# Row norms taken from the transposed x instead of from loaded rows

## The chip, the cores and the metric

The kernel runs on all 8 cores of one Trainium2 chip, each with its own 256 tokens. The metric is device time in microseconds of the slowest core. Before the change, three runs gave 289.88, 290.87 and 290.88 us; the median is 290.87 us. The profiled execution is a fourth run of 291.28 us.

## The reference

One layer of a hybrid trunk over 2048 tokens of 1024 channels, all float32. In short:

```python
h = x * rsqrt(mean(x*x, axis=-1) + 1e-6) * norm_pre
xa, b, c, zA, q, k, v, zB, gA, gB = split(h @ w_in)
A  = (silu(zA) * b * conv3_causal(c * xa)) @ w_proj_a
Bb = (silu(zB) * sliding_window_attention_with_sinks(q, k, v)) @ w_proj_b
m  = sigmoid(gA) * A + sigmoid(gB) * Bb
x  = x + rms_norm(m @ w_out, norm_post)
```

The attention works in chunks of 64 tokens and sees its own chunk and the one before it, so each core also needs the 64 tokens ahead of its own (the halo). What the change touches is only the factor `rsqrt(mean(x*x))`, one number for each of the 320 tokens (256 own, 64 halo).

## The kernel before, in words

**Numbers in three parts.** Each matrix product is made of three TensorE (PE) matmuls: every operand is split into a high part (rounded to the fp32r type, written by ScalarE, ACT) and a low part (the rest, written by VectorE, DVE). So each weight piece (128 x 1024) goes DRAM -> `w_raw` (ring of 5) -> `w_hi` (`split_hi`, L572, ACT) -> `w_lo` (`split_lo`, L766, DVE), the last two in rings of 8. There are 88 pieces, loaded by the queue of SyncE (SP) one after the other; `load(p)` waits until the low part of piece p - 5 is made.

**Jobs.** The work is a list of jobs, each the product for one 128 x 256 (or 320) result in one PSUM bank: 24 matmuls, 8 steps of k with three each. Jobs 0 and 1 are v and k, 2 to 5 the first half of q, 6 to 9 of zb, 10 to 13 of xa, 14 to 17 of c, 18 to 21 of za, and so on. Jobs 2 to 5 need pieces 2 to 5, jobs 6 to 9 pieces 6 to 9, and so on; piece n of a chunk serves steps k = 2n and 2n + 1. Jobs 0 and 1, 2 to 5, and 6 and 7 run side by side (for each k, one step of every job); later ones run one after the other.

**The norm.** x comes transposed (channels on the partitions, 320 tokens as columns) in the five head loads (`stage`, L344), with the weights of v and k. It is multiplied by `norm_pre` but not by the row factor; the projections are linear, so the row factor (`rstd`) is applied when a bank is emptied ("drained"). For the row factor alone the kernel also loads x by rows (`x_rows`, two loads of 512 KB, L348) and the halo rows (256 KB, L349), after piece 4 and ahead of piece 5. ACT squares and sums each along the row (`x_norm`, L624), DVE adds the epsilon (`x_mean`, L853), GpSimd (POOL) takes the power -0.5 (L1051), and PE spreads the 320 numbers over all partitions (`norm_spread`, L479 and L484, 5 matmuls into bank 5), after step k = 5 of jobs 2 to 5. ACT copies the result out (L732) and makes four small forms of it (L630 to L633). The x rows are needed once more at the end, for the residual.

**Order.** Every engine walks the same list of jobs in program order and does beside job j what tables written out by hand say: `HI_BESIDE[j]` and `LO_BESIDE[j]` (which pieces are split), `DRAINED_BESIDE[j]` (whose bank DVE empties, `first_part`), `SPLIT_BESIDE[j]` (whose second handling follows: `act_part` on ACT in the same j, `second_part` on DVE in j + 1; for q this is the drain itself). An instruction that waits blocks all behind it on its engine.

**Banks.** Jobs 0 to 5 use banks 0, 1, 2, 3, 6, 7. Job 6 and later ones take banks 0 to 3 in turn, so job 6 needs job 0 drained, job 8 job 2, and job 10 job 6 again. Bank 4 is for transposes (v after job 6, L418), bank 5 for scores and the spread norm, 6 and 7 for scores and values. zb and the other channel-major jobs are drained in pairs with the second of the pair.

**Names of the steps below.** L875 drains a zb pair into `gates`, L663 takes its tanh on ACT, L930 multiplies. L644 and L914 write the high and low parts of the keys, L655 and L924 those of the queries, L709 and L1002 those of the turned v. L434 are the scores, L580 (ACT) and L774 (DVE) take them from PSUM. L883 drains a c pair, L828 and L832 are the convolution.

Of the kernel before, what the change touches and what calls it, by code (L numbers as in the profile page):

```python
# [56 lines left out]

ROWS_BEFORE = 5
# [83 lines left out]
FIRST_COUNTS = {1: (3, 1), 2: (1, 3, 0, 0)}  # L142
# [20 lines left out]
def build_program():  # L163
# [9 lines left out]
    x_halo = dram("x_halo", [HALO, D])  # L173
# [34 lines left out]
    def xt(k):  # L208
        begin = HEAD_PARTS[HEAD_PART[k]][0]
        at = KT + begin * (TH + KV) + (k - begin) * TH  # L210
        return stage[:, at:at + TH]
# [6 lines left out]
    def kv_split(ring, n):  # L218
# [13 lines left out]
    halo_rows = gates[0:HALO, :, :].rearrange("p k n -> p (k n)")  # L232
# [8 lines left out]
    x_sq, x_ms, x_rstd, half_rstd = (sb(n, [P, len(BLOCKS)]) for n in ("x_sq", "x_ms", "x_rstd", "half_rstd"))  # L241
# [15 lines left out]
    rows_loaded = [sem(f"rows_loaded{n}") for n in range(len(BLOCKS))]  # L257
    consts_loaded, gpost_loaded = map(sem, ("consts_loaded", "gpost_loaded"))
    pool_set, ident_ready, twin_ready, nsink_ready = map(sem, ("pool_set", "ident_ready", "twin_ready", "nsink_ready"))
    xsq_done, xms_ready, xrs_ready, rstd_spread, rstd_ready, rstd2_ready = map(  # L260
        sem, ("xsq_done", "xms_ready", "xrs_ready", "rstd_spread", "rstd_ready", "rstd2_ready"))
# [71 lines left out]
    with ctx, nc.Block() as block:  # L333

        @block.sync
        def _(sp):
# [26 lines left out]
        def _(pe):  # L363
# [31 lines left out]
            def channel_jobs(jobs, tokens, wide=WIDE):  # L395

                for k in range(KT):
# [4 lines left out]
                    if NORM_JOB in jobs and k == NORM_AFTER:  # L402
                        norm_spread()
# [18 lines left out]
            def scores(s):  # L422
# [5 lines left out]
                else:  # L428
                    pe.wait_ge(rstd2_ready, 1)
                    pe.wait_ge(*drained(EARLY - 1))  # L430
# [43 lines left out]

            def norm_spread():

                pe.wait_ge(xrs_ready, 1)
                for n, (begin, end) in enumerate(BLOCKS):
                    mm = nc.tensor.matmul(bank[:, SCORE_BANK, begin:end], x_rstd[:, n:n + 1].to_broadcast([P, P]),  # L479
# [3 lines left out]
                for n in range(2):  # L483
                    mm = nc.tensor.matmul(bank[:, SCORE_BANK, TH + n:TH + NC:2], twin[:, n, :], x_rstd[:, 0:NT],  # L484
# [7 lines left out]
            for j, (kind, tile, first, n) in enumerate(JOBS):  # L492
# [67 lines left out]
        def _(act):  # L560
# [566 lines left out]
```

## Time and profile before

| | us |
|---|---|
| three runs | 289.88, 290.87, 290.88 |
| profiled execution, device time | 291.28 |
| its span (slowest core, core 3) | 289.5 |
| the other cores' spans | 285.8 to 287.6 |
| PE busy, of the span | 277.6 (96%) |
| PE weight loads busy | 258.0 (89%) |
| DVE busy | 194.0 (67%) |
| ACT busy | 165.8 (57%) |

The span of a core goes from its first to its last instruction. The device time of the profiled execution is 1.78 us above the longest span. Unless a row says otherwise it is of core 3. Matmul rows have modelled ends: the distance between two starts is what counts, not the length written.

### The profile page before, as it was taken

How to read it: one execution, taken by the hardware profiler on the slowest of the kernel's cores; microseconds unless marked ns; L12 is line 12 of the kernel's file. 1: busy time of each engine (PE TensorE's matmuls, PEld its weight loads, DVE VectorE, ACT ScalarE, POOL GpSimd, SP SyncE). 2: the span in 40 equal slices, each digit the busy share in tenths (PEclk: the TensorE clock that was granted, in tenths of full speed). 3: DMA queues.
4: the chain of work that ended last, by engine and by line, in shares of the span. 5: the costliest groups of instructions: out<-in, count | busy, mean ns of one | idle time of the engine just before them, and what ended most of it. 6: DMA issues, size and time to landing. Idle time of an engine off the chain costs nothing.

```text
span 289.5 us, 5483 instructions; the slowest of 8 cores (285.8 to 289.5 us)
## 1 busy us (share of the span) xinstructions
PE 277.6 (96%) x1866; PEld 258.0 (89%) x1866; DVE 194.0 (67%) x274; ACT 165.8 (57%) x297; POOL 3.1 (1%) x12
## 2 busy tenths in 40 slices
PE   7697999999999999999999999999999999999992
PEld 7687999999999999999999988888888888888891
DVE  2642988869968867878787666594883574479142
ACT  4636967367556628739646779659753615526020
POOL 1001000000000000000000000000000000000000
PEclk9799999999999999999999999999999999999998
DMA  6998679957726652564845442655655538523021
GB/s 172 304 299 307 184 250 186 322 163 204 221 84 208 196 178 87 207 200 102 275 155 147 147 145 74 217 168 185 231 203 162 208 126 305 162 75 144 1 75 72
DMA packets 14651, 51.76 MB, mean 179 GB/s; under 512 B 1760, under 2 KB 1760, under 8 KB 14624
## 3 DMA queue, kind: packets, MB, share of 16 engines
q1 hardware_dynamic: 14480, 51.39, 56.2%
q8 instruction: 16, 0.26, 0.4%
q14 instruction: 11, 0.09, 0.1%
q10 hardware_dynamic: 144, 0.02, 0.0%
HBM read 50.35 MB, written 1.05 MB: 178 GB/s over the span
## 4 chain that ended last, share of the span: by engine, by line
PE 88%; DMA 6%; SPq 2%; ACT 1%; issue 0%; DVE 0%; POOL 0%; DVEq 0%; POOLq 0%; ACTq 0%
PE bank L368 84%; DMA x_rows<-x_own 6%; PE bank L434 1%; PE bank L446 1%; SPq L341 1%; SPq L344 1%; PE bank L471 1%; ACT gates L624 0%; ACT gate_b L624 0%; POOL x_rstd L1051 0%; PE bank L479 0%; DVE x_rows L1033 0%; SPq L348 0%; DVEq L333 0%; POOLq L333 0%
## 5 line engine op out<-in xcount | busy, mean ns | idle before, releaser
L766 DVE TENSOR_TENSOR w_lo<-w_raw,w_hi 128x1024 fp32r<-128x1024 f32 x88 | 105.7, 1220 | 32.4 <-ACT w_hi L572 32.2
L368 PE MATMUL bank<-h_hi,w_hi 128*128 128x258 f32 (+1 forms) x400 | 114.7, 287 | 2.7 <-DVE w_lo L761 2.2
L368 PE MATMUL bank<-h_lo,w_hi 128*128 128x258 f32 (+1 forms) x400 | 113.9, 285 | 0.0
L368 PE MATMUL bank<-h_hi,w_lo 128*128 128x258 f32 (+1 forms) x400 | 113.7, 284 | 0.0
L572 ACT ACTIVATE w_hi<-w_raw 128x1024 fp32r<-128x1024 f32 x88 | 88.6, 1050 | 16.8 <-PE bank L368 8.8
L368 PEld LDWEIGHTS bank<-h_hi,w_hi 128*128 128x128 f32 x400 | 76.0, 190 | 3.1 <-issue 3.1
L368 PEld LDWEIGHTS bank<-h_lo,w_hi 128*128 128x128 f32 x400 | 76.0, 190 | 0.0
L368 PEld LDWEIGHTS bank<-h_hi,w_lo 128*128 128x128 f32 x400 | 76.0, 190 | 0.0
L368 PE MATMUL bank<-w_hi,ua_hi 128*128 128x512 f32 (+1 forms) x72 | 26.7, 371 | 0.0
L368 PE MATMUL bank<-w_hi,ua_lo 128*128 128x512 f32 (+1 forms) x72 | 26.4, 366 | 0.0
L368 PE MATMUL bank<-w_lo,ua_hi 128*128 128x512 f32 (+1 forms) x72 | 26.3, 366 | 0.0
L586 ACT ACTIVATE probs<-probs,negm,q_scale 128x128 f32<-128x128 f32 x32 | 15.4, 484 | 17.3 <-DVE negm L788 17.3
L368 PE MATMUL bank<-w_hi,h_hi 128*128 128x512 f32 x64 | 25.1, 392 | 0.0
L368 PE MATMUL bank<-w_lo,h_hi 128*128 128x512 f32 x64 | 25.0, 390 | 0.0
L368 PE MATMUL bank<-w_hi,h_lo 128*128 128x512 f32 x64 | 25.0, 390 | 0.0
L368 PEld LDWEIGHTS bank<-w_hi,ua_hi 128*128 128x128 f32 x72 | 13.6, 189 | 2.3 <-issue 0.3
L368 PEld LDWEIGHTS bank<-w_hi,ua_lo 128*128 128x128 f32 x72 | 13.6, 189 | 2.3
L368 PEld LDWEIGHTS bank<-w_lo,ua_hi 128*128 128x128 f32 x72 | 13.6, 189 | 2.1
L368 PEld LDWEIGHTS bank<-w_hi,h_lo 128*128 128x128 f32 x64 | 12.0, 188 | 2.5
L368 PEld LDWEIGHTS bank<-w_hi,h_hi 128*128 128x128 f32 x64 | 12.0, 188 | 2.3
L368 PEld LDWEIGHTS bank<-w_lo,h_hi 128*128 128x128 f32 x64 | 12.0, 188 | 2.3
L674 ACT ACTIVATE gates<-bank,half_rstd 128x512 f32<-128x512 f32 x8 | 5.5, 681 | 13.7 <-PE bank L368 13.7
(103 smaller groups left out, 286.6 us busy)
## 6 DMA issues: line engine op xcount, KB each, us to landing
w_raw<-pieces SPq DMA_DIRECT2D x88, 512.0 KB, 4.6
stage<-head SPq DMA_DIRECT2D x3, 576.0 KB, 8.5
x_rows<-x_own SPq DMA_DIRECT2D x2, 512.0 KB, 17.4
out<-x_rows SPq DMA_DIRECT2D x4, 256.0 KB, 2.1
stage<-norm_post SPq DMA_DIRECT2D x1, 512.0 KB, 9.2
stage<-head SPq DMA_DIRECT2D x1, 292.0 KB, 3.2
stage<-head SPq DMA_DIRECT2D x1, 288.0 KB, 3.5
gates<-x_halo SPq DMA_DIRECT2D x1, 256.0 KB, 18.7
```

The lines of the kernel that those rows point to most:

```text
L341: sp.dma_start(w_raw[:, p % RAW, :], pieces[p]).then_inc(raw_loaded[p % RAW], 16)
L344: sp.dma_start(stage[:, HEAD_AT[n]:HEAD_AT[n + 1]], head[n]).then_inc(head_loaded[n], 16)
L368: mm = nc.tensor.matmul(dst, s, v, start=first and n == 0, stop=last and n == 2)
L434: mm = nc.tensor.matmul(scores_banks[:, c // 2, c % 2, :, :], queries[:, s % 4, c, :], keys[:, s % GROUPS, :, c * CHUNK:(c + 2) * CHUNK], ...
L446: mm = nc.tensor.transpose(bank[:, TURN_BANK, c * P:(c + 1) * P], probs[:, s % 2, c, :], ident[:, :])
L471: mm = nc.tensor.transpose(bank[:, TURN_BANK + n % 2, k * P:(k + 1) * P], merged[:, t, at:at + P], ident[:, :])
L572: A.activation(w_hi[:, p % RING, :], w_raw[:, p % RAW, :], ACT.Copy).then_inc(whi_ready, 1)
L586: A.activation(probs[:, s % 2, c, :], probs[:, s % 2, c, :], ACT.Exp, bias=negm[:, c:c + 1], scale=q_scale[:, c:c + 1], accum_out=esum[:, ...
L674: A.activation(tanh_wide[:, t, :], job_bank(j), ACT.Tanh, scale=half_rstd[:, t:t + 1]).then_inc(frees(j), 1)
L766: V.tensor_tensor(w_lo[:, p % RING, :], w_raw[:, p % RAW, :], f(w_hi[:, p % RING, :]), ALU.subtract).then_inc(wlo_ready, 1)
```

## The change

The row loads leave the start of the kernel. The sums of squares come from the transposed x that is there anyway: ACT squares it (5 instructions, each beside a weight split), DVE adds the eight tiles of 320 columns pairwise down to one (3 additions of 640 columns, one of 320), and PE sums over the partitions with three small matmuls (`row_means`) whose moving operand is two columns of -0.5. Two DVE instructions then make mean plus epsilon. The squares lie in `x_rows` and `gates`, which are free at that time. Row means come after jobs 6 and 7, the spread norm after job 8. Jobs 6 and 7 get banks 4 and 5, so that jobs 0 and 1 may hold theirs; banks 6 and 7 take the means and the spread norm. The draining of q, k, v and zb, the splits of the pieces 10 to 13, and the turning of v are moved to other jobs. The x rows are loaded behind pieces 24 and 32, the halo rows no more.

The diff, cut to its core (declarations, and the same bank renamed in `norm_forms`, left out):

```diff
-EARLY_BANKS = (0, 1, 2, 3, VALUE_BANK, VALUE_BANK + 1)
-EARLY = len(EARLY_BANKS)
-JOB_BANK = [EARLY_BANKS[j] if j < EARLY else (j - EARLY) % JOB_BANKS for j in range(len(JOBS))]
+EARLY_BANKS = (0, 1, 2, 3, VALUE_BANK, VALUE_BANK + 1, TURN_BANK, SCORE_BANK)
+EARLY = 6
+JOB_BANK = [EARLY_BANKS[j] if j < len(EARLY_BANKS) else (j - EARLY) % JOB_BANKS for j in range(len(JOBS))]
...
-NORM_JOB = 2
-DRAINED_BESIDE = {0: [], 1: [], NORM_JOB: [0, 1], NORM_JOB + 1: [2, 3]}
-DRAINED_BESIDE.update((j, [j]) for j in range(NORM_JOB + 2, len(JOBS)))
-SPLIT_BESIDE = {**DRAINED_BESIDE, NORM_JOB: [], NORM_JOB + 1: [3, 1], 5: [], 11: [11, 5]}
-NORM_AFTER = 5
-TURN_V_AFTER = EARLY
+NORM_JOB, NORM_AFTER = EARLY, EARLY + 2
+MEAN_JOB, MEAN_AFTER = EARLY, EARLY + 1
+SQUARES = HEAD_PARTS
+SQUARES_BESIDE = {2: (0, 1), 3: (2,), 4: (3,), 5: (4,)}
+SUMS_BESIDE = {4: (0,), 5: (1,), 6: (2, 3)}
+ROWS_AT = {24: 0, 32: 1}
+DRAINED_BESIDE = {j: [] for j in range(EARLY)}
+DRAINED_BESIDE.update((j, [j]) for j in range(EARLY, len(JOBS)))
+DRAINED_BESIDE[NORM_JOB] = [0, 1]
+SPLIT_BESIDE = {**DRAINED_BESIDE, NORM_JOB: [], 3: [3], 4: [5], 8: [1]}
+TURN_V_AFTER = 10
...
-FIRST_COUNTS = {1: (3, 1), 2: (1, 3, 0, 0)}
+FIRST_COUNTS = {1: (3, 1), 2: (1, 3, 0, 0), 3: (3, 1, 0, 0)}
+AHEAD = (1, 2)
...
-            beside[j - ahead * (chunk in FIRST_COUNTS)] += pieces[:n]
+            beside[j - ahead * (chunk in AHEAD)] += pieces[:n]
...
+    row_squares = x_rows[:, :, :].rearrange("p t d -> p (t d)")
+    last_squares = gates[:, :, :].rearrange("p k n -> p (k n)")
+    row_sums = row_squares[:, 0:TH]
+    def squares_of(k, n):
+        at = row_squares[:, k * TH:(k + n) * TH] if k < KT - 2 else last_squares[:, (k - KT + 2) * TH:(k - KT + 2 + n) * TH]
+        return at
...
-            for p in range(KV_PIECES, ROWS_BEFORE):
+            for p in range(KV_PIECES, NPIECES):
                 load(p)
-            for t in range(NT):
-                sp.dma_start(x_rows[:, t, :], x_own[t]).then_inc(rows_loaded[t], 16)
-            sp.dma_start(halo_rows, x_halo).then_inc(rows_loaded[NT], 16)
-            for p in range(ROWS_BEFORE, NPIECES):
-                load(p)
+                if p in ROWS_AT:
+                    t = ROWS_AT[p]
+                    sp.wait_ge(sums_added, 4)
+                    sp.wait_ge(means_done, 1)
+                    sp.dma_start(x_rows[:, t, :], x_own[t]).then_inc(rows_loaded[t], 16)
                 if p == 2 * RING:
                     sp.wait_ge(wlo_ready, KV_PIECES)
+                    sp.wait_ge(xsq_done, len(SQUARES))
...
-                    if NORM_JOB in jobs and k == NORM_AFTER:
-                        norm_spread()
...
                 pe.wait_ge(*drained(JOB["v", 0]))
+                pe.wait_ge(*drained(EARLY + 1))
...
+            def row_means():
+                pe.wait_ge(sums_added, 4)
+                pe.wait_ge(*drained(EARLY - 1))
+                for n, (begin, end) in enumerate(BLOCKS):
+                    mm = nc.tensor.matmul(bank[0:end - begin, VALUE_BANK + 1, 2 * n:2 * n + 2], row_sums[:, begin:end],
+                                          mhalf[:, 0:2], start=True, stop=True)
+                mm.then_inc(means_done, 1)
             def norm_spread():
                 pe.wait_ge(xrs_ready, 1)
+                pe.wait_ge(*drained(EARLY - 1))
...
+                if j == MEAN_AFTER:
+                    row_means()
+                if j == NORM_AFTER:
+                    norm_spread()
...
-            def x_norm():
-                for n, rows in enumerate([x_rows[:, t, :] for t in range(NT)] + [halo_rows]):
-                    act.wait_ge(rows_loaded[n], 16)
-                    squared = y[:, n, :] if n < NT else halo_rows
-                    i_ = A.activation(squared, rows, ACT.Square, scale=D ** -0.5,
-                                      accum_out=x_sq[0:rows.shape[0], n:n + 1])
-                i_.then_inc(xsq_done, 1)
+            def x_squares(n):
+                k, end = SQUARES[n]
+                A.activation(squares_of(k, end - k), xt(k, end - k), ACT.Square).then_inc(xsq_done, 1)
...
-                if j == NORM_JOB - 2:
-                    x_norm()
...
                 if j == NORM_JOB:
+                    act.wait_ge(rstd_spread, 1)
+                    A.activation(rstd[:, :], bank[:, VALUE_BANK, 0:TH], ACT.Copy).then_inc(rstd_ready, 1)
+                if j == NORM_JOB + 1:
                     norm_forms()
...
             def x_mean():
-                dve.wait_ge(xsq_done, 1)
-                V.tensor_scalar(x_ms[:, :], x_sq[:, :], EPS, None, ALU.add).then_inc(xms_ready, 1)
+                dve.wait_ge(means_done, 1)
+                means = bank[:, VALUE_BANK + 1, 0:2 * len(BLOCKS)].rearrange("p (n w) -> p n w", w=2)[:, :, 0]
+                V.tensor_scalar(x_ms[:, 0:NT], means[:, 0:NT], -2.0 / D, EPS, ALU.mult, ALU.add).then_inc(xms_ready, 1)
+                V.tensor_scalar(x_ms[0:HALO, NT:], means[0:HALO, NT:], -2.0 / D, EPS, ALU.mult, ALU.add).then_inc(xms_ready, 1)
+            def sum_squares(step):
+                tiles = (4, 6, 8, 8)[step]
+                dve.wait_ge(xsq_done, [end for _, end in SQUARES].index(tiles) + 1)
+                if step:
+                    dve.wait_ge(sums_added, step)
+                pair, half = row_squares[:, 0:2 * TH], row_squares[:, TH:2 * TH]
+                if step < 3:
+                    V.tensor_tensor(pair, pair, squares_of(tiles - 2, 2), ALU.add).then_inc(sums_added, 1)
+                else:
+                    V.tensor_tensor(row_sums, row_sums, half, ALU.add).then_inc(sums_added, 1)
...
-                if j == NORM_JOB - 1:
+                if j == MEAN_JOB:
                     x_mean()
...
-            pool.wait_ge(xms_ready, 1)
+            pool.wait_ge(xms_ready, 2)
```

## Rows read from the trace of the kernel before

**Rows 1.** the cores: span, mean granted TensorE clock
```profile
core 3: 289.5 us, clock 0.990
...
core 4: 287.4 us, clock 0.991
...
core 5: 287.6 us, clock 0.998
```

**Rows 2.** the page's costliest groups: line, instruction, count, busy us, mean ns, idle
```profile
L572 ACT ACTIVATE w_hi<-w_raw 128x1024 fp32r<-128x1024 f32 x88 | 88.6, 1050 | 16.8 <-PE bank L368 8.8
```

**Rows 3.** chain of waits that ended last: start us, us, what
```profile
74.38 2.86 PE bank L368 x24
```

**Rows 4.** timeline of PE, core 3: start us, us, instruction, idle and releaser
```profile
17.59 0.28 PE L368 MATMUL bank<-h_hi,w_hi 128*128 128x258 f32 x1
...
21.16 0.36 PE L368 MATMUL bank<-h_hi,w_hi 128*128 128x258 f32 x1 [0.56 <-DVE w_lo L766]
...
28.67 0.85 PE L479 MATMUL bank<-ident,x_rstd 128*128 128x128 f32 x6 [1.56 <-POOL x_rstd L1051]
...
29.36 0.56 PE L484 MATMUL bank<-x_rstd,twin 128*128 128x2 f32 x4
...
29.78 0.36 PE L368 MATMUL bank<-h_hi,w_hi 128*128 128x258 f32 x1
...
38.44 0.60 PE L418 MATMUL bank<-ident,stage 128*128 128x128 f32 x4
...
56.50 0.28 PE L368 MATMUL bank<-h_hi,w_hi 128*128 128x258 f32 x1
```

**Rows 5.** timeline of PE, core 4
```profile
18.20 0.28 PE L368 MATMUL bank<-h_hi,w_hi 128*128 128x258 f32 x1
...
36.52 0.60 PE L418 MATMUL bank<-ident,stage 128*128 128x128 f32 x4
```

**Rows 6.** timeline of PE, core 5
```profile
26.24 0.85 PE L479 MATMUL bank<-ident,x_rstd 128*128 128x128 f32 x6 [0.63 <-POOL x_rstd L1051]
```

**Rows 7.** a stretch: us, PE, PEld, DVE, ACT, POOL busy, PEclk, DMA share, GB/s
```profile
20.00:25.00 5.00, 4.44 (x38) 4.26 (x37) 2.24 (x2) 2.21 (x3) 0.00 (x0) 1.00 1.03 327
```

**Rows 8.** timeline of ACT, core 3
```profile
25.05 1.06 ACT L624 ACTIVATE gate_b<-x_rows 128x1024 f32<-128x1024 f32 x1 [1.70 <-DMA x_rows<-x_own]
...
30.02 0.44 ACT L732 ACTIVATE rstd<-bank 128x320 f32<-128x320 f32 x1 [0.57 <-PE bank L484]
...
34.96 1.91 ACT L644 ACTIVATE keys<-stage 64x320 fp32r<-64x320 f32 x4
...
42.82 0.63 ACT L663 ACTIVATE gates<-gates 128x512 f32<-128x512 f32 x1 [1.20 <-DVE gates L875]
```

**Rows 9.** timeline of POOL, core 3
```profile
27.66 0.86 POOL L1051 TENSOR_TENSOR x_rstd<-x_ms,mhalf 128x3 f32<-128x3 f32 x1 [25.30 <-DVE x_ms L853]
```

**Rows 10.** timeline of DVE, core 3
```profile
27.34 0.17 DVE L853 TENSOR_SCALAR x_ms<-x_sq 128x3 f32<-128x3 f32 x1 [4.80 <-ACT gates L624]
...
28.29 2.49 DVE L766 TENSOR_TENSOR w_lo<-w_raw,w_hi 128x1024 fp32r<-128x1024 f32 x2 [0.77 <-ACT w_hi L572]
...
31.51 3.50 DVE L766 TENSOR_TENSOR w_lo<-w_raw,w_hi 128x1024 fp32r<-128x1024 f32 x3
...
35.04 1.39 DVE L924 TENSOR_TENSOR queries<-bank,queries 64x512 fp32r<-64x512 f32 x2
...
36.98 1.99 DVE L914 TENSOR_TENSOR keys<-stage,keys 64x320 fp32r<-64x320 f32 x4 [0.55 <-ACT keys L644]
...
42.04 0.69 DVE L875 TENSOR_TENSOR gates<-bank,rstd 128x512 f32<-128x512 f32 x1
...
51.26 0.68 DVE L1002 TENSOR_TENSOR v_lo<-bank,v_hi 128x512 fp32r<-128x512 f32 x1
...
57.46 0.69 DVE L774 TENSOR_TENSOR probs<-bank,probs 128x512 f32<-128x512 f32 x1 [0.25 <-ACT probs L580]
...
67.88 1.22 DVE L766 TENSOR_TENSOR w_lo<-w_raw,w_hi 128x1024 fp32r<-128x1024 f32 x1
```

More of the change, by code:

```diff
@@ L56 @@
 PIECE_ENDS = [end * KV_PIECES % KT == 0 for _, end in HEAD_PARTS]
-ROWS_BEFORE = 5
 WARM = 10
@@ L256, in build_program @@
     head_loaded = [sem(f"head_loaded{n}") for n in range(len(HEAD_PARTS))]
-    rows_loaded = [sem(f"rows_loaded{n}") for n in range(len(BLOCKS))]
+    rows_loaded = [sem(f"rows_loaded{n}") for n in range(NT)]
     consts_loaded, gpost_loaded = map(sem, ("consts_loaded", "gpost_loaded"))
     pool_set, ident_ready, twin_ready, nsink_ready = map(sem, ("pool_set", "ident_ready", "twin_ready", "nsink_ready"))
-    xsq_done, xms_ready, xrs_ready, rstd_spread, rstd_ready, rstd2_ready = map(
-        sem, ("xsq_done", "xms_ready", "xrs_ready", "rstd_spread", "rstd_ready", "rstd2_ready"))
+    xsq_done, sums_added, means_done, xms_ready, xrs_ready, rstd_spread, rstd_ready, rstd2_ready = map(
+        sem, ("xsq_done", "sums_added", "means_done", "xms_ready", "xrs_ready", "rstd_spread", "rstd_ready", "rstd2_ready"))
     hhi_ready, hlo_ready = map(sem, ("hhi_ready", "hlo_ready"))
@@ L429, in scores @@
                     pe.wait_ge(rstd2_ready, 1)
-                    pe.wait_ge(*drained(EARLY - 1))
+                    pe.wait_ge(*drained(EARLY + 1))
                 if VALUES_BEFORE_SCORES[s]:
@@ L473, in merged_turned @@
                 mm.then_inc(mT_done, 1)
+            def row_means():
[5 more added lines that the diff above has]
+                mm.then_inc(means_done, 1)
             def norm_spread():
                 pe.wait_ge(xrs_ready, 1)
+                pe.wait_ge(*drained(EARLY - 1))
                 for n, (begin, end) in enumerate(BLOCKS):
-                    mm = nc.tensor.matmul(bank[:, SCORE_BANK, begin:end], x_rstd[:, n:n + 1].to_broadcast([P, P]),
+                    mm = nc.tensor.matmul(bank[:, VALUE_BANK, begin:end], x_rstd[:, n:n + 1].to_broadcast([P, P]),
                                           ident[:, 0:end - begin], start=True, stop=True)
@@ L483, in norm_spread @@
                 for n in range(2):
-                    mm = nc.tensor.matmul(bank[:, SCORE_BANK, TH + n:TH + NC:2], twin[:, n, :], x_rstd[:, 0:NT],
+                    mm = nc.tensor.matmul(bank[:, VALUE_BANK, TH + n:TH + NC:2], twin[:, n, :], x_rstd[:, 0:NT],
                                           start=True, stop=True)
@@ L617, in merged_hi @@
                              scale=0.5).then_inc(mhi_ready, 1)
-            def x_norm():
-                for n, rows in enumerate([x_rows[:, t, :] for t in range(NT)] + [halo_rows]):
-                    act.wait_ge(rows_loaded[n], 16)
-                    squared = y[:, n, :] if n < NT else halo_rows
-                    i_ = A.activation(squared, rows, ACT.Square, scale=D ** -0.5,
-                                      accum_out=x_sq[0:rows.shape[0], n:n + 1])
-                i_.then_inc(xsq_done, 1)
+            def x_squares(n):
+                k, end = SQUARES[n]
+                A.activation(squares_of(k, end - k), xt(k, end - k), ACT.Square).then_inc(xsq_done, 1)
             def norm_forms():
-                A.activation(q_scale[:, :], bank[:, SCORE_BANK, TH:TH + NC], ACT.Copy, scale=SCALE)
-                A.activation(q_nscale[:, :], bank[:, SCORE_BANK, TH:TH + NC], ACT.Copy, scale=-SCALE)
+                A.activation(q_scale[:, :], bank[:, VALUE_BANK, TH:TH + NC], ACT.Copy, scale=SCALE)
+                A.activation(q_nscale[:, :], bank[:, VALUE_BANK, TH:TH + NC], ACT.Copy, scale=-SCALE)
                 A.activation(half_rstd[:, :], x_rstd[:, :], ACT.Copy, scale=0.5)
-                A.activation(rstd2[:, :], bank[:, SCORE_BANK, 0:TH], ACT.Square).then_inc(rstd2_ready, 1)
+                A.activation(rstd2[:, :], bank[:, VALUE_BANK, 0:TH], ACT.Square).then_inc(rstd2_ready, 1)
             def act_part(j, kind, tile):
@@ L691, in _ @@
                 split_hi(p)
+                for n in SQUARES_BESIDE[p]:
+                    x_squares(n)
             act.wait_ge(pool_set, 3)
@@ L728, in _ @@
                     merged_hi(0, 0)
+                for p in HI_BESIDE[j]:
+                    split_hi(p)
+                    for n in SQUARES_BESIDE.get(p, ()):
+                        x_squares(n)
                 if j == NORM_JOB:
                     act.wait_ge(rstd_spread, 1)
-                    A.activation(rstd[:, :], bank[:, SCORE_BANK, 0:TH], ACT.Copy).then_inc(rstd_ready, 1)
-                for p in HI_BESIDE[j]:
-                    split_hi(p)
-                if j == NORM_JOB:
+                    A.activation(rstd[:, :], bank[:, VALUE_BANK, 0:TH], ACT.Copy).then_inc(rstd_ready, 1)
+                if j == NORM_JOB + 1:
                     norm_forms()
@@ L970, in _ @@
                     split_lo(p)
+                    for step in SUMS_BESIDE.get(p, ()):
+                        sum_squares(step)
                 if j in SUM_AT:
@@ L978, in _ @@
                     split_lo(p)
+                    for step in SUMS_BESIDE.get(p, ()):
+                        sum_squares(step)
                 if j in TURNED_AT and kind in TOKEN_MAJOR:
@@ L1110, in lay_out @@
             **{f"head{n}": np.ascontiguousarray(part) for n, part in enumerate(head)},
-            "x_halo": np.ascontiguousarray(padded[core * T:core * T + HALO]),
             "x_own": np.ascontiguousarray(x[core * T:(core + 1) * T].reshape(NT, P, D)),
```

11 lines of the change are left out of this document (5 added, 6 removed).

## The prediction

> **What bounds the kernel now.** I read the cores first, then the chain of waits, then PE's timeline, and last the timelines of the engines that feed it. PE is busy for 96% of the span, and the spans differ by core: 289.5 us on core 3, 287.4 and 287.6 on cores 4 and 5 [rows 1]. Where do they part? From the turning of v on (L418), all cores take the same time: core 3 starts it at 38.44 and ends 251.1 us later, core 4 at 36.52 and ends 250.9 later [rows 1, 4, 5]. So only PE's way to that point counts. Call E the start of jobs 2 to 5: 17.59 on core 3, 18.20 on core 4 [rows 4, 5]. A job of 24 matmuls is 2.86 us [rows 3]. From E to the norm are 3/4 of four jobs, 8.58 us: core 4 needs no wait there (18.20 + 8.58 = 26.78, + norm 1.11 + 1/4 of four jobs 2.86 + jobs 6 and 7 5.72 = 36.47, seen 36.52). Core 3 waits twice: 0.56 us for the low part of piece 3, and 1.56 us for the power of POOL, which waits for the squares of the x rows [rows 4, 9]; those waited for the rows' DMA (ACT idle 1.70 us before the second, at 25.05 [rows 8]). Core 5 waits 0.63 us for POOL [rows 6]. The norm's five matmuls cost 29.78 - 28.67 = 1.11 us of PE on every core [rows 4].
>
> So the row loads cost something only on the cores where they come late, and the slowest core is one of those.
>
> **The change, part by part.**
>
> (a) The waits. With the sums from the transposed x, the power is wanted after job 8 instead of inside jobs 2 to 5. Core 3 loses 1.56, core 5 0.63. Piece 5 no longer queues behind 1.25 MB of rows, 4 us at the 327 GB/s of that stretch [rows 7], nor its split behind the row squares: its low part, begun at 28.29 before [rows 10], is needed at E + 8.58 = 26.2 and should come some 5 us earlier; piece 6, needed at E + 11.44 = 29.0, likewise. The wait for piece 3 (0.56) stood at a time when the rows shared the DMA; I take it as gone, with 0 to 0.56 left as bounds. Spans then: core 3 289.5 - 2.12 = 287.4, core 5 287.0, core 4 287.4 as before. The slowest is 287.4: a gain of 2.1, no more, since core 4 had nothing to lose.
>
> (b) `row_means`, new on PE on every core: three matmuls with a 128-column stationary and two columns moving. The nearest row is L484, two matmuls of that shape in four passes, 29.78 - 29.36 = 0.42 us, 0.105 a pass [rows 4]. Six passes are 0.63. Bounds: one pass each, 0.32; six at L479's 0.115 and 0.2 for restarting after its waits, 0.9. I take 0.63. It is not hidden: PE has no idle time at that point.
> The Trainium skill (TensorE: Matmul & The Clock Gate, "Wait — 56ns, not 53.3ns?") lets small matmuls start every 25 ns or so; by that the six passes would be an estimated 0.15 us and the total 0.5 lower. The trace doesn't agree for this shape (105 ns a pass, each with a 128-column weight load of its own), so the row decides.
>
> (c) `norm_spread` moves behind job 8: same 1.11 us. Let M be the start of `row_means`, E + 17.16 (34.75 on core 3). The sums are long made. q's second pair must be drained: its jobs end at M - 5.72, ACT's two copies per pair and DVE's 1.39 per pair [rows 10] follow at once and end near M - 3. If DVE is behind (on core 3 it makes seven low parts at 1.17 [rows 10], four additions, taken at under 0.9 each since they are at most 640 wide against a low part's 1024, and both q drains between 20 and 34), it just reaches M; no stall. Then x_mean, two of 0.17, the power 0.15 later and 0.86 long [rows 9, 10]: ready at about M + 2.3, wanted at M + 0.63 + 2.86 = M + 3.5. Slack 1.2, hidden by job 8.
>
> (d) Behind x_mean DVE has been blocked from about M - 3 on, with pieces 10 to 12 (1.17 each) behind it: done at M + 4.7. PE wants them in job 10, at M + 10.3. Hidden.
>
> (e) The drains after the norm. Let S be the start of job 9 (M + 4.6). ACT copies rstd at S + 0.24 to S + 0.68 (30.02 against 29.78 [rows 4, 8]). DVE drains v and k to S + 1.6. ACT splits piece 13 (1.05 [rows 2]), DVE follows to S + 2.9, drains the first zb pair (0.69) to S + 3.56, ACT's tanh comes 0.1 later and takes 0.63, then the keys 1.91 to S + 6.1 [rows 8]; DVE's low keys 1.99, to S + 8.15; then the second zb pair 0.69, to S + 8.84 [rows 10]. Job 12 needs this one's bank: PE comes there after jobs 9, 10, the turning of v (0.36) and job 11, at S + 8.94. A tie with 0.1 us for the semaphore: 0.05, bounds 0 and 0.5.
>
> (f) ACT stands in the second zb tanh until S + 8.9, so piece 14 is split to S + 10.5, then v's high part, 15, 16, 17. DVE's low part of 17 ends near S + 16.1; PE wants it at S + 17.3. But the first scores are then taken from PSUM later: DVE at S + 16.75, where before it was at 57.46 with job 14 starting at 56.50, which is S + 16.1 on this scale (job 14 starts at S + 15.13) [rows 4, 10]. That 0.66, and the low part of v (0.61 at the head of the next work [rows 10]), which now falls behind job 15's drain instead of beside job 11, push the low part of piece 21: before 67.88 to 69.10, needed in job 18's step 6 at 56.50 + 19 quarter steps of 0.715 = 70.1, a slack of 1.0; now 1.27 later. A stall of about 0.4 with the semaphore, bounds 0 (waits for ACT before it absorb the shift) and 1.3. Later chunks have no v to carry.
>
> (g) The x rows behind pieces 24 and 32: 512 KB each into a queue whose pieces are asked for five ahead; SP waits for sums long made. `norm_post` has been such a load after piece 16, and PE has no wait after 21.16 but POOL's. Zero; the residual needs them 200 us later.
>
> Sum on the slowest core: 287.4 + 0.63 + 0.05 + 0.4 = 288.5, and 1.78 outside the span, 290.3 us. Against the profiled 291.28 that is 1.0 less; against the median of 290.87, which must already contain a smaller wait of the same kind, 0.6 less (0.2%). About 0.5% (1.45 us) is what a measurement can tell from no change.
>
> **The rivals.**
>
> Cheap and free (B): means at 0.32, neither (e) nor (f) stalls. 287.4 + 0.32 + 1.78 = 289.5, and 289.1 if the core with the late start (18.20) is a little earlier that time. For it: both stalls are differences of long chains with errors of 0.3. Against it: L484's own row.
>
> The power collides with the splits (C), on the slower side. POOL's power now falls beside DVE's low parts of 10 to 12, which stand ready in a row. If POOL can't run beside them, it ends after them: M + 4.65 + 0.86, and PE waits at M + 3.5 until M + 5.65, 2.2 us; 290.3 + 2.2 = 292.5. It decides once the power comes 1.2 us late. For: in rows 10 the pair of low parts that begins inside the power (28.29, POOL until 28.52) takes 2.49, where three took 3.50 (2.36 for two). Against: the power itself isn't longer for it, 0.86. The Trainium skill (SBUF — State Buffer, "SBUF: two separate sides") has VectorE and GpSimd lock one port pair against each other, for the whole instruction, when VectorE has two SBUF operands and GpSimd reads SBUF; the 0.13 us fit that, and by it alone the power waits for one split (1.15), within the slack, unless it loses again.
>
> The wait only moves (D): a core whose DMA is late (piece 3 at 21.16) still waits for pieces, 1 us or so at 3 and 5, beside (b), (e) and (f): 287.4 + 1.0 + 1.1 + 1.78 = 291.3. For: piece 3 was late with only few of the rows moved. Against: 1.25 MB less in the queue.
>
> **How the numbers follow.** Forecast A 0.47 (its own range 289.7 to 290.9), B 0.23, C 0.14, D 0.16. The time is A's, 290.3. The range from 289.2 to 292.0 leaves out half of C and the low end of B. Faster by over 0.5% means under 289.42: half of B and a little of A, 0.2. Slower means over 292.3: most of C, 0.12. The rest 0.68.
>
> **What would show it.** Right: no PE wait on POOL on any core; every core that had none before ends later, by 0.6 to 1.1; the spans of the cores lie closer together; L418 later against E. (b): distance from the first row-means matmul to job 8. (e): PE idle before job 12, releaser the zb drain (L875). (f): PE idle inside job 18, releaser a low part. Wrong: a PE wait before the spread norm on POOL (C), waits on low parts before E + 17 (D), or stalls far beyond 0.5 in (e) or (f), as the hand-made order is denser there than my chains say; or a start E that moves on all cores, which nothing here should do.

## The result and the profile after

The changed kernel took 292.52 us (median of 11 runs) against 290.56 for the kernel before (11 runs on the same chip): a ratio of 1.0065, 95% interval 1.0045 to 1.0085. It is slower by about 0.65%, where I had forecast 290.3 us and no difference that can be measured. The time is also outside my range (289.2 to 292.0). Some executions fall into a slower state, in which one die shows a lower clock: every ratio and interval here leaves them out, while the medians hold them, which matters most for the third chip below, where the kernel before has a median of 290.51 us with nine such runs and 289.63 without.

The profiled execution of the kernel after took 293.52 us. First its page: the span, and the busy time of the engines.

```profile
span 292.1 us, 5510 instructions; the slowest of 8 cores (289.4 to 292.1 us)
...
PE 280.4 (96%) x1872; PEld 260.3 (89%) x1872; DVE 196.5 (67%) x279; ACT 164.9 (56%) x296; POOL 4.1 (1%) x12
```

Then the cores of the kernel after, with the span and mean granted clock of each:

```profile
core 0: 292.1 us, clock 0.987
core 1: 290.0 us, clock 0.993
core 2: 290.8 us, clock 0.992
core 3: 291.2 us, clock 0.986
core 4: 289.4 us, clock 0.993
core 5: 290.1 us, clock 0.990
core 6: 289.8 us, clock 0.992
core 7: 289.8 us, clock 0.990
```

No core is near the 287.4 us at which I had put them all; the fastest has 289.4. So this is no matter of one late core.

Two measures are enough for what follows. **E** is the start of jobs 2 to 5 on PE, as in the prediction. **The way** is the distance from E to the start of the last matmul. Behind it the span has 5.9 to 6.3 us before (mean 5.96) and 6.1 to 6.5 after (mean 6.28); those 0.3 us more are given back outside the span, where the profiled device time exceeds it by 1.42 us after and by 1.78 before. By core:

| | E | the way from E to the last matmul |
|---|---|---|
| before | 16.4 to 18.2, mean 17.3 | 263.34 to 263.38 on cores 0, 1, 4, 7; 263.54 on 6; 264.39, 264.37 on 2, 5; 266.00 on 3 |
| after | 17.3 to 20.2, mean 18.5 | 265.56 to 265.69 on all eight |

Before, four cores had the bare way of 263.4, and the others that plus their waits: for the norm, and on core 3 also for piece 3 [rows 4, 6]. After, the waits for the norm are gone from every core, as forecast, and every core has the same way, 2.2 us longer than the bare one. Where it is lost is seen in PE's timeline of core 1 (start, modelled length, instruction, idle time before and what ended it):

```profile
18.24 0.28 PE L378 MATMUL bank<-h_hi,w_hi 128*128 128x258 f32 x1
...
35.38 0.71 PE L489 MATMUL bank<-mhalf,x_rows 128*128 128x2 f32 x6
36.02 0.39 PE L378 MATMUL bank<-h_hi,w_hi 128*128 128x258 f32 x1
36.24 0.28 PE L378 MATMUL bank<-h_lo,w_hi 128*128 128x258 f32 x1
...
68.79 0.28 PE L378 MATMUL bank<-h_hi,w_lo 128*128 128x258 f32 x1
69.15 0.36 PE L378 MATMUL bank<-h_hi,w_hi 128*128 128x258 f32 x1
...
96.92 0.28 PE L378 MATMUL bank<-h_hi,w_lo 128*128 128x258 f32 x1
97.84 0.35 PE L378 MATMUL bank<-pt_hi,v_hi 128*128 128x256 f32 x1 [0.65 <-DVE pt_lo L824]
...
151.26 0.28 PE L378 MATMUL bank<-h_hi,w_lo 128*128 128x258 f32 x1
151.67 0.59 PE L443 MATMUL bank<-keys,queries 128*128 128x256 f32 x3
```

Read the distances between starts; in a running job one is 0.12.

- 35.38 to 36.24, the row means: 0.64 for six passes and 0.22 instead of 0.12 for the first matmul after them. Together 0.73 us.
- 68.79 to 69.15: 0.36, and the next distance is longer too. 0.32 us, at the weight piece that step (f) named, piece 21, whose low part DVE ends at 69.00 (first row below).
- 96.92 to 97.84: PE waits for the low half of the first turned probabilities. In the kernel before, no wait stands there (the second row below is its core 1). 0.88 us.
- 151.26 to 151.67, before the first scores of the second half of q. 0.29 us; of what it waits for, only a row of PE's weight loads says something (third row):

```profile
67.78 1.22 DVE L787 TENSOR_TENSOR w_lo<-w_raw,w_hi 128x1024 fp32r<-128x1024 f32 x1
...
95.56 0.28 PE L368 MATMUL bank<-pt_hi,v_hi 128*128 128x256 f32 x1
...
151.64 0.54 PEld L443 LDWEIGHTS bank<-keys,queries 128*128 128x128 f32 x4 [0.31 <-issue]
```

0.73 + 0.32 + 0.88 + 0.29 = 2.22. That is the whole of what the way grew by, and it stands on every core.

### The profile page after: what moved, and what is told of

Read it like the earlier page. It is cut to its first block, busy times and chain, and to the rows that moved or that the text cites. A ratio compares the mean times of both kernels' runs of the same rounds, so it can differ in the third digit from the quotient of the medians.

```text
span 292.1 us, 5510 instructions; the slowest of 8 cores (289.4 to 292.1 us)
## 1 busy us (share of the span) xinstructions
PE 280.4 (96%) x1872; PEld 260.3 (89%) x1872; DVE 196.5 (67%) x279; ACT 164.9 (56%) x296; POOL 4.1 (1%) x12
## 4 chain that ended last, share of the span: by engine, by line
PE 93%; DMA 3%; DVE 1%; issue 1%; ACT 1%; DVEq 0%; SPq 0%; POOLq 0%; ACTq 0%
PE bank L378 89%; DMA stage<-head 3%; PE bank L443 1%; PE bank L455 1%; PE bank L480 1%; ACT w_hi L595 0%; SPq L352 0%; DVE x_rows L1073 0%; DVE w_lo L782 0%; DVE pt_lo L824 0%; DVEq L341 0%; PE bank L498 0%; POOLq L341 0%; ACT h_hi L706 0%; PE bank L489 0%
## 5 line engine op out<-in xcount | busy, mean ns | idle before, releaser
L378 PEld LDWEIGHTS bank<-h_hi,w_hi 128*128 128x128 f32 x400 | 76.8, 192 | 3.7 <-issue 3.6
L378 PEld LDWEIGHTS bank<-h_lo,w_hi 128*128 128x128 f32 x400 | 76.9, 192 | 0.0
## 6 DMA issues: line engine op xcount, KB each, us to landing
stage<-head SPq DMA_DIRECT2D x1, 292.0 KB, 3.3
```

The source lines that it names most:

```text
L378: mm = nc.tensor.matmul(dst, s, v, start=first and n == 0, stop=last and n == 2)
```

## The experiments

All are judged by their time and by the way from E. Those named a_deep, a_halo, a_order and b_rows7 ran on one chip with the kernel before (290.49 us median, 25 runs); b_free, a_v11, a_fix and c_rows on another (289.73, 23 runs); a_nomeans, a_fixnm and c_rows2 on a third (290.51, 23 runs).

**What the start does.** In the profile of the kernel after, E was 1.2 us later in the mean than before. Does the change move it, by its loads or by where its inputs lie?

```diff
 a_deep (kernel after)
-                if p >= RAW:
+                if p >= RAW + KV_PIECES:
 a_halo (kernel after)
+    x_halo = dram("x_halo", [HALO, D])     # declared, never read
 b_rows7 (kernel before)
-ROWS_BEFORE = 5
+ROWS_BEFORE = 7
```

> The kernel after, with the loads of pieces 5 and 6 issued without waiting for a low part (their slots of the raw ring were never used before), so that SyncE's queue is as full between 5.7 and 10.6 us as it was before the change. E is the start of jobs 2 to 5, a mean over cores of 17.2 us before and 18.5 after in the two profiled runs. Theory queue depth: the later E comes from the queue running shallow once the row loads are gone; E goes back to about 17.2, the mean span of the cores from 290.0 to about 289.0, the time to about 291.3. Rival placement or chance: E stays near 18.3 and the time near 292.3. From E on both expect no change (271.7 us to the end).

> The kernel after, with the halo rows declared again as an input of the same size and in the same place, but not loaded. Theory placement of the tensors in DRAM: E goes back to about 17.2 us and the time to about 291.3. Rivals queue depth and chance: no change, E near 18.3, time 292.3.

> The kernel before, with the x rows and the halo rows loaded behind piece 6 instead of behind piece 4; piece 5 waits for a low part until about 10.6 us, so the queue gets nothing new from 5.7 us on, as in the kernel after. Theory queue depth: E moves from 17.2 to about 18.3 us on the mean of the cores although nothing else is changed ahead of E; the norm then waits longer for the rows (some 3 us more on PE), time 293 to 295. Rivals placement and chance: E stays near 17.2.

Measured: a_deep 292.47 us, ratio 1.0048 (1.0019 to 1.0077), way 265.64; a_halo 292.48, 1.0068 (1.0042 to 1.0095), way 265.71. E had a mean of 18.3 and 17.7, and in the other variants of the kernel after (below) 17.0 to 18.1. The mean over the eight profiles of the kernel after and these variants is 17.7, against 17.3 for the kernel before and 17.5 for b_rows7. So E differs by more than half a microsecond either way from one execution to the next, neither theory shows, and nothing here says that the change moves the start; with one profile of each kernel, a few tenths can't be excluded. b_rows7 took 296.11, ratio 1.0183 (1.0137 to 1.0229); E was 17.5, about the same as with the rows behind piece 4, but PE waited 2.8 to 4.7 us for the norm, on every core. Late rows hurt through the norm's wait and not through the start.

**What the waits for the row loads were worth.** The kernel before, with nothing of the norm at the start. It leaves out the sums of squares: the row factor is a constant. The norm's matmuls, the power and all copies stay.

```diff
 b_free (kernel before)
-            for t in range(NT):
-                sp.dma_start(x_rows[:, t, :], x_own[t]).then_inc(rows_loaded[t], 16)
-            sp.dma_start(halo_rows, x_halo).then_inc(rows_loaded[NT], 16)
             for p in range(ROWS_BEFORE, NPIECES):
                 load(p)
+                if p in (24, 32):
+                    t = (24, 32).index(p)
+                    sp.dma_start(x_rows[:, t, :], x_own[t]).then_inc(rows_loaded[t], 16)
...
-                if j == NORM_JOB - 2:
-                    x_norm()
```

> The kernel before without its row norms: the early loads of the x rows and of the halo rows and the three squares of ScalarE are left out, the sums of squares are a constant (the output is computed with a wrong row factor), the x rows for the residual are loaded behind pieces 24 and 32. Nothing can wait for the norm and nothing is added, so this is the most that taking the row loads away can give. My prediction's step (a) took 2.1 us off the slowest core for it: 288.4. Rival: the slowest core of most executions isn't slow by the wait for the rows, but by a late start E (late head loads, lower clock), which stays; then the mean of the cores falls by the mean wait of the profiled run, 0.6 us (287.8 to 287.2), and the time only by about 0.5, to 290.0.

Measured: 290.1 us, ratio 1.001 (0.9987 to 1.0032). All eight cores have a way of 263.5 to 263.7, so not one waits for the norm; the 0.2 us above the bare way are lost around the first values, and why was not found. Still nothing is gained. The slowest core took 288.4 us on average (11 runs) and that of the kernel before 288.1 (22 runs). The rival in the expectation had the time right, but not the mean of the cores, which it lowered by 0.6: it is 287.2 in both. Its slowest core in the profile is core 0. The stretches of core 0 (from, to, length, busy time of each engine, granted clock, DMA share, GB/s), and its first wait for x after 8 us, on ACT:

```profile
12.50:15.00 2.50, 2.50 (x15) 2.50 (x14) 2.50 (x6) 2.50 (x6) 0.00 (x0) 0.71 1.02 283
15.00:17.50 2.50, 2.50 (x13) 2.50 (x12) 1.74 (x3) 1.25 (x2) 0.00 (x0) 0.61 1.01 315
...
10.06 0.56 ACT L687 ACTIVATE h_hi<-stage 128x320 fp32r<-128x320 f32 x1 [2.81 <-DMA stage<-head]
```

And the same of core 0 of the kernel after, its slowest (E = 20.19):

```profile
12.50:15.00 2.50, 2.50 (x11) 2.50 (x11) 2.08 (x4) 2.09 (x6) 0.00 (x0) 0.50 0.94 291
15.00:17.50 2.50, 2.50 (x11) 2.50 (x10) 2.34 (x5) 2.21 (x6) 0.00 (x0) 0.50 0.97 334
...
9.95 0.56 ACT L706 ACTIVATE h_hi<-stage 128x320 fp32r<-128x320 f32 x1 [2.46 <-DMA stage<-head]
```

A core with its full clock, for comparison: core 0 of the kernel before (E = 16.54).

```profile
15.00:17.50 2.50, 2.50 (x21) 2.50 (x20) 1.95 (x2) 1.06 (x1) 0.00 (x0) 1.00 0.98 326
```

The third part of x lands at about 10.0 us, where it was 8.7 on core 3 of the kernel before. PE then has 0.3 and 0.4 us of work between 10 and 12.5 us, and after that it is granted between half and 0.71 of its clock for 5 us: 11 to 15 matmuls in 2.5 us, where core 0 of the kernel before has 21. Core 3 of the kernel after is a third case: the second part of x landed at 7.8 us and the third at 9.8 (5.2 and 8.7 on core 3 before), PE stood idle for 2.05 us until 9.6, and ran at 0.50 to 0.63 of its clock from 10 to 17.5 (E = 19.52). A late third part isn't needed for a lower clock: in the kernel before it came at 8.7 to 8.9 us on cores 0, 1, 2, 3, 6 and 7, of which 0, 2 and 6 kept their full clock and 1, 3 and 7 did not. What goes together there is clock and E: cores 0, 2, 5 and 6 had the full clock from 10 to 17.5 us and an E of 16.4 to 17.1; cores 1, 3, 4 and 7 were granted between 0.50 and 0.61 in at least one stretch of 2.5 us and had an E of 17.6 to 18.2. In the profiles of the kernel after and of b_free the last core is the one with the latest E.

**The waits behind the norm.** Two suspects for the 0.32 and the 0.88: the low part of v, now in the middle of the first scores' work on DVE; and the pieces 10 to 13, whose splits come later.

```diff
 a_v11 (kernel after)
-                if j == TURN_V_AFTER + 5:
+                if j == TURN_V_AFTER + 1:
 a_order (kernel after)
-..., 3: (3, 1, 0, 0)}
+..., 3: (4, 0, 0, 0)}
-                if j == MEAN_JOB:
-                    x_mean()
                 for p in LO_BESIDE[j][1:]:
                     split_lo(p)
+                    if p == 12:
+                        x_mean()
 a_fix: both, with x_mean behind the low part of piece 11
```

> The kernel after with one edit: the low part of v is made beside job 11 instead of job 15, so ahead of the first scores. Theory: between the first scores (job 13) and the first values VectorE and ScalarE run as one chain that doesn't wait for PE, so the 0.6 us of that instruction inside it is carried along: without it the wait for piece 21 (0.3) goes and that for the low half of the turned probabilities shrinks from 0.8 to about 0.2, unless the instruction only pushes the first maxima by the same 0.6. E to the last matmul: 264.7 to 265.0 instead of 265.6. Rival: the lag comes from the late norm alone, and stays at 265.6.

> The kernel after, with all four pieces 10 to 13 split at job 6, ahead of the copy of rstd, and the mean step put between the low parts of 12 and 13, so that v, k and the first zb pair are drained one split earlier. Theory lag: VectorE and ScalarE come out of the norm about 1 us late against PE, and the waits for the low part of piece 21 (0.3 us), for the low half of the turned probabilities (0.9) and before the scores of the second half (0.3) are one lag seen three times; all three go, 1.5 us less from E to the end (270.2 instead of 271.7), time about 291.0. Rival: the three have causes of their own; only the first goes, 0.3 us less.

> The kernel after with three edits: all four pieces 10 to 13 split at job 6, the mean step behind the low part of piece 11 (behind that of 12 it came late, and POOL's power with it), the low part of v beside job 11. Theory lag: no wait of PE is left but the row means' own 0.73 us; E to the last matmul 264.1 (263.4 before without a wait), mean of the cores 288.6, time 291.0. Rival: part of the waits has another cause, above 264.6.

Measured: a_v11 292.07 us, ratio 1.0076 (1.0052 to 1.01), way 265.69: no gain, both waits stay. Its DVE takes the first maxima 3.69 us after the first scores began (core 1; 2.59 before, 3.07 after), so the instruction moved ahead of them pushes them by the same 0.6. a_order 291.81, 1.0051 (1.002 to 1.0081), mean way 265.98: the wait at piece 21 is gone and the one before the values is down to 0.64, but cores 1, 2, 3 and 6 now wait 0.38 to 1.59 us for the power. a_fix 290.76, ratio 1.0042 (1.0023 to 1.0062), way 264.45 to 265.43, mean 264.73: both waits are gone. So neither move alone takes the second wait away and the two together do. What is left by PE's timeline are the row means, the pause of 0.29, and on core 1 a wait of 0.72 for the power.

**The row means alone.** In these two `row_means` is left out (the row factor is a constant); the two small DVE operations stay at their place and wait for job 7.

```diff
 a_nomeans (kernel after); a_fixnm (a_fix)
-                if j == MEAN_AFTER:
-                    row_means()
...
-                dve.wait_ge(means_done, 1)
+                dve.wait_ge(job_done, MEAN_AFTER + 1)
```

> The kernel after with `row_means` left out of TensorE (the row factor of the norm is then a constant; VectorE's two small operations stay, at the same place, and wait for job 7 instead). Theory of parts: the 2.2 us between the start of jobs 2 to 5 and the last matmul are a sum of 0.73 (row means), 0.32 (piece 21), 0.88 (turned probabilities) and 0.29 (pause before scores 4). Then this one takes 264.9 (265.6 - 0.73) and its time is about 0.7 us under the kernel after. Rival: the waits that come later absorb it (they hang on ScalarE's and VectorE's chains, not on TensorE's place), and the way stays above 265.3. Second question: if the pause before scores(4) is an effect of TensorE's instructions for the row means, it is gone and the way is 264.6.

> Low part of v beside job 11, pieces 10 to 13 all split at job 6 with x_mean behind the low part of 11, and `row_means` left out as well (row factor a constant): every cost that was found taken away but the pause before scores(4). Theory of parts: 264.73 measured with the row means, less 0.73, is 264.0, and 263.7 if the pause goes with them; the time then lies 0.3 to 0.6 us above the kernel before, inside what can be told from no change. Rival: something more in the change costs time that was not found; then it stays at 264.5 or more and 1 us above.

Measured: a_nomeans 290.98 us, ratio 1.0044 (1.0022 to 1.0066), way 264.80 to 265.09, mean 264.91, where 264.9 was expected. The costs add up, and a microsecond that PE saves at 35 us is not eaten by the later waits. The pause before scores(4) stays, so it isn't an effect of the row means. PE's timeline of core 1, the wait at 96 and the pause:

```profile
95.19 0.28 PE L377 MATMUL bank<-h_hi,w_lo 128*128 128x258 f32 x1
96.13 0.36 PE L377 MATMUL bank<-pt_hi,v_hi 128*128 128x256 f32 x1 [0.67 <-DVE pt_lo L821]
...
149.57 0.28 PE L377 MATMUL bank<-h_hi,w_lo 128*128 128x258 f32 x1
149.98 0.47 PE L442 MATMUL bank<-keys,queries 128*128 128x256 f32 x2
```

a_fixnm took 291.2 us, ratio 1.0041 (1.0011 to 1.0071), about 1.2 us above before, where I had expected at most 0.6. Five cores do have a way of 263.67 to 263.88 (the bare 263.4 with the pause and up to 0.2 more). Cores 2, 4 and 6 have 265.53, 267.07 and 265.59. POOL, PE and a stretch of core 4:

```profile
35.78 2.84 POOL L1088 TENSOR_TENSOR x_rstd<-x_ms,mhalf 128x3 f32<-128x3 f32 x1 [33.41 <-DVE x_ms L873]
...
38.88 0.85 PE L497 MATMUL bank<-ident,x_rstd 128*128 128x128 f32 x6 [1.50 <-POOL x_rstd L1088]
...
40.00:43.80 3.80, 3.80 (x22) 3.80 (x22) 2.18 (x4) 2.43 (x8) 0.00 (x0) 0.57 1.10 149
```

The power of three numbers takes 2.84 us, PE waits 1.50 us for it, and after that wait the granted clock is 0.57 for most of 4 us. Only cores 2, 4 and 6 have a power of 2.84; the other five have 1.72. The power also starts later on the three, 18.5 to 18.6 us after E against 17.8 to 17.9, so both the later start and the length are in their waits. DVE's two low parts run back to back beside it on core 4 (first row), but also on core 3 (second row), where the power takes 1.72:

```profile
35.56 2.34 DVE L784 TENSOR_TENSOR w_lo<-w_raw,w_hi 128x1024 fp32r<-128x1024 f32 x2
...
35.73 2.36 DVE L784 TENSOR_TENSOR w_lo<-w_raw,w_hi 128x1024 fp32r<-128x1024 f32 x2
```

**The new order with the old norm.** If the waits on the rows go and no row means come, is something won? Both take the order and banks of the kernel after, with the low part of v beside job 11, and square the loaded rows.

```diff
 c_rows (kernel after)
+            for t in range(NT):        # behind piece 4, as before
+                sp.dma_start(x_rows[:, t, :], x_own[t]).then_inc(rows_loaded[t], 16)
-NORM_JOB, NORM_AFTER = EARLY, EARLY + 2
+NORM_JOB, NORM_AFTER = EARLY, EARLY + 1
+                if j == 2:
+                    x_norm()
 c_rows2: rows behind piece 7, NORM_AFTER = EARLY + 2, x_norm behind the drains of q
```

> The kernel after's order and banks, but the norm from the loaded rows as before: rows and halo rows loaded behind piece 4, squared on ScalarE behind the splits of pieces 7 to 9, no sums on VectorE, no row means on PE, the norm spread right after jobs 6 and 7, the low part of v beside job 11. If the order is what was good in the change and the row means what was bad, this is the better of both: no wait for the rows on any core, nothing added on PE. E to the last matmul 263.4 on all cores, mean of the cores 287.2, time 289.9 against 290.5 of before. Rival: squares and drains of q collide on ScalarE (3.7 us of squares ahead of the drains) and job 8 or the spread waits, 0.5 us or more.

> The order, banks and place of the norm of the kernel after (spread behind job 8), but the sums from the loaded rows: x rows and halo rows loaded behind piece 7, ScalarE squares them (3.3 us) after the drains of q and before the high parts of pieces 10 to 12; no squares of x transposed, no row means; low part of v beside job 11. Theory: the change's gain (no TensorE wait on the norm inside jobs 2 to 5) without its costs: 263.4 to 263.7 from the start of jobs 2 to 5 to the last matmul on every core, and a time equal to the kernel before within 0.3 us, since the waits that are gone were worth nothing on the slowest core. Rival: the late squares push the high parts of 10 to 12 and with them the chain behind the norm, as in the version that loaded behind piece 4; then 264.5 or more and a time 1 us or more above.

Measured: c_rows 294.75 us, ratio 1.0178 (1.0155 to 1.0201), way 266.6 to 269.4; c_rows2 ratio 1.0127 (1.0098 to 1.0157), way 265.6 to 268.3. In both the rival held. In c_rows PE waits 1.4 to 2.5 us for the drain of q, some 20 us after E, and on seven cores 0.2 to 1.3 for a low part before. c_rows2, core 4, the waits of PE, and ACT, DVE and POOL before the second:

```profile
32.92 0.36 PE L378 MATMUL bank<-h_hi,w_hi 128*128 128x258 f32 x1 [1.63 <-DVE w_lo L787]
...
39.82 0.85 PE L498 MATMUL bank<-ident,x_rstd 128*128 128x128 f32 x6 [0.95 <-POOL x_rstd L1085]
...
50.95 0.36 PE L378 MATMUL bank<-h_hi,w_hi 128*128 128x258 f32 x1 [0.76 <-DVE gates L908]
...
30.38 1.06 ACT L593 ACTIVATE w_hi<-w_raw 128x1024 fp32r<-128x1024 f32 x1 [6.79 <-DMA w_raw<-pieces]
...
38.38 0.17 DVE L874 TENSOR_SCALAR x_ms<-x_sq 128x3 f32<-128x3 f32 x1 [1.52 <-ACT gates L645]
...
38.70 0.86 POOL L1085 TENSOR_TENSOR x_rstd<-x_ms,mhalf 128x3 f32<-128x3 f32 x1 [36.34 <-DVE x_ms L874]
```

ACT stands idle for 6.79 us until the piece behind the rows has landed, the squares (35.04 to 38.28) come too late for the power, and the second zb pair is drained too late for job 12, the place of step (e). With the 1.25 MB behind piece 4, 6 or 7, the three places tried, something behind them is late on some core. No variant beat the kernel before.

## Why the prediction was wrong, step by step

**(a), the gain of 2.1 us on the slowest core: wrong, and the larger miss.** The mechanism was seen rightly: every wait for POOL inside jobs 2 to 5 is gone. Its worth was not. I took the one profiled execution, in which core 3 was both the slowest and the one with 2.1 us of waits (2.6 of way), as the rule [rows 1, 4]. In that execution the waits did make the slowest core: it lay 2.3 us above the mean core, 2.0 of them by its way and 0.3 by E. b_free has no such wait on any core and is as slow as before: between 0.1% faster and 0.3% slower. The slowest core of an execution lies 1.2 us above the mean core before (24 runs), 1.1 above after (10) and 1.1 above in b_free, where the ways of the cores differ by 0.1 only: there the distance is made before E, and it goes with the clock granted between 10 and 17.5 us. So a late core is there whether rows are loaded or not. For the other executions of the kernel before there is no trace, only span and mean clock: in 42 of 60 the mean clock of its slowest core is within 0.001 of the lowest of the eight, where on average two of the eight cores lie. This fits a late start by the clock as the usual cause, but doesn't show where in the span the clock was low, and why the mean of the cores didn't fall in b_free stays open. The prediction set the median 0.4 us under the profiled run, since that must hold a smaller wait, and kept 1.7 us of gain.

**(b), the row means at 0.63: nearly right.** 0.64 for the six passes and 0.1 for the restart, 0.73 in all; leaving them out gave 0.7 back. L484's row [rows 4] was the right guide.

**(c) and (d): hidden as forecast, but the power's length was wrong.** The row means begin 17.1 us after E, DVE makes the two small operations 0.8 later, and the spread norm starts at 38.98 on core 1, 3.6 after the row means, without a wait. But the sum had the power at 0.86 and it took 1.83: half of the slack of 1.2 was used up by what rival C named. POOL's power, and DVE beside it, on core 1 of the kernel after:

```profile
36.57 1.83 POOL L1091 TENSOR_TENSOR x_rstd<-x_ms,mhalf 128x3 f32<-128x3 f32 x1 [34.21 <-DVE x_ms L876]
...
36.45 3.50 DVE L787 TENSOR_TENSOR w_lo<-w_raw,w_hi 128x1024 fp32r<-128x1024 f32 x3
```

1.83 us on all eight cores, where it was 0.86 before [rows 9]. It ends at 38.40, 0.6 us ahead of the spread norm.

**(e), the tie at job 12: right,** no wait there in the kernel after.

**(f), piece 21: right in place and size** (0.32 for 0.4). What followed was the wrong step: "Later chunks have no v to carry." The lag that DVE and ACT take on before the first values isn't given back at piece 21, where PE waited only a third of a microsecond for it. Counted from the first scores, the first maxima were 0.48 us later than before, and after the low part of v the lag was 1.07. From there to the first values DVE and ACT hand the softmax's steps and the splits to each other and never wait for a matmul that would have set them right. DVE of core 1, the kernel after and then the kernel before:

```profile
95.55 1.23 DVE L787 TENSOR_TENSOR w_lo<-w_raw,w_hi 128x1024 fp32r<-128x1024 f32 x1 [1.77 <-ACT w_hi L595]
96.69 0.69 DVE L824 TENSOR_TENSOR pt_lo<-bank,pt_hi 128x512 fp32r<-128x512 f32 x1
...
94.17 0.68 DVE L803 TENSOR_TENSOR pt_lo<-bank,pt_hi 128x512 fp32r<-128x512 f32 x1
```

The low half of the probabilities starts 41.82 us after the first scores; before it was 40.59. Still 1.23 late, 27 us after piece 21. PE, itself 0.3 later by piece 21, had hardly any room there and waits 0.88. That both halves of the lag count is shown by a_v11 (still 1.25 late at this place), a_order (0.8, core 4) and a_fix (0.2, core 3).

**The pause before scores(4), 0.29 us: not foreseen, cause open.** It is in the kernel after and in the seven variants with its norm, with and without row means, on all eight cores (0.31 or 0.46 in the weight loads' row), and not in the kernel before, b_free, b_rows7 or c_rows. No semaphore's wait is shown; the row says issue. In c_rows2 it is absent there, but one of the same look (0.35, issue) stands before the first values. c_rows has the new order and banks, so these alone don't bring it. It stands at the same instruction whatever comes ahead of it in time; that suggests the program's instructions as its cause, but nothing shows it.

**(g), the rows behind pieces 24 and 32: right,** as far as the traces show: after E, PE waits for no piece in the kernel after but piece 21, and in b_free, which loads them at the same place, for none.

**The sum.** I forecast a gain of 1.7 against the median and costs of 1.1; measured are a gain of 0 (between 0.4 us gained and 0.9 lost, by b_free's interval) and costs of 2.2. The 2.8 us between these sums account for the 2.6 by which the difference to before (forecast -0.6, measured +2.0) was missed.

**The rivals.** C's time, 292.5, is what was measured, but not by C's mechanism: it asked for a PE wait before the spread norm, and there is none. C's wait does appear in a_order, where the power starts up to 20.6 us after E instead of 18.3 (0.4 to 1.6 us on four cores), and in a_fixnm, where it takes 2.84 on three. C leaned on the pair of low parts at 28.29 that takes 2.49 instead of 2.36: those 0.13 us are no sign of a collision, since the second of the pair started at 29.55, just after ACT had ended its high part at 29.45, and the first, begun inside the power, took 1.23 like others. B and D fell: the row means cost what L484 said, and after E no core waits for pieces 3 or 5. The error behind all four was one: none had a case in which the gain is nothing.

**The power and the splits.** Where no low part is running as the power starts, it takes 0.86 us, also when one begins before it ends (before, c_rows2, and cores 3 and 7 of b_free). Where one is running, it takes 1.70 to 1.92 (after, a_order, the other six cores of b_free, most of a_fix and a_fixnm), and ends 0.7 us after that low part. On four cores it took 2.84 (a_fixnm, cores 2, 4 and 6; a_fix, core 1) and ended 0.7 after the second low part. The number of low parts beside it doesn't decide: two stand back to back on the cores with 1.72 as well. What does was not found. The Trainium skill (SBUF — State Buffer, "SBUF: two separate sides") says that VectorE and GpSimd lock a shared port pair against each other for whole instructions. By that rule the power waits for the low part that is running, and for the next one if it loses again; the steps of about 1 us agree with it, where a low part is 1.17, and the hedge in the prediction, "unless it loses again", has its case in the 2.84. In the other direction these traces don't show it: low parts that begin inside the power take 1.23 us, no more than others.

## What to carry to other kernels

On several cores, split each core's span at a point that all share and look at many executions before you put a price on a wait: a wait of 2 us on the core that happens to be last may be worth nothing if other cores are often late by another cause, while 0.7 us on every core is paid in full. When a step is moved on an engine that isn't the bound, follow its lag until the engine next waits for the bound; every deadline on the way is to be held against the lag, not only the first. An experiment that makes the suspected cost free (here b_free) tells what is to be won before anything is built to win it.

## What was unexpected of the hardware

- A GpSimd power of 3 numbers per partition took 0.86 us with no VectorE low part running as it began, about 1.8 with one running, and on four cores 2.84, with the same low parts beside it as where it took 1.72.
- TensorE fell to half its clock (1.2 GHz) after stretches with little work: 0.50 granted for 5 us on core 0 of the kernel after, behind the gap from 10 to 12.5 us. The same wait may or may not bring it: cores 2 and 4 of a_fixnm both waited 1.5 us for the power (1.45 and 1.50), core 2 kept its full clock and core 4 was granted 0.57 over 3.8 us. Against the 263.8 of the others, core 2 has 1.7 us more of way and core 4 3.3.
- A pause of 0.3 us on TensorE with no semaphore's wait shown, at one place on all eight cores, and in c_rows2, with other instructions ahead, at another.
